# Gate products of the attention stage in eighths of a chunk, one on each side of the turns of the probabilities

## The chip, the cores and the metric

The kernel runs on one core of a Trainium2 chip. The metric is the device time of one execution, in microseconds (us). Its median before the change is 1432.29 us over 3 runs, from 1431.11 to 1432.62.

## The reference

One layer of a hybrid decoder over 256 tokens of width 1024, all in fp32. One projection of the normalized input makes the inputs of three branches and of three gates:

```
h = rms_norm(x, ln1)
z = h @ w_in
zr, z_dil, z_memq, z_gate = jnp.split(z, cut, axis=-1)
y_rwkv = rwkv7_time_mix(zr, ...)            # a recurrence over the tokens
y_dil = dilated_attention(dq, dk, dv, ...)   # 4 heads of each of 3 groups, merged
y_mem = memory_cross_attn(z_memq, mem, ...)  # 4 heads, 256 memory tokens
g = jax.nn.sigmoid(z_gate).reshape(bsz, s, N_BRANCHES, D_MODEL)
mixed = (g[:, :, 0] * (y_rwkv @ p_rwkv) + g[:, :, 1] * (y_dil @ p_dil)
         + g[:, :, 2] * (y_mem @ p_mem))
x = x + mixed @ w_out
x = x + moe_ffn(rms_norm(x, ln2), ...)       # top 4 of 32 experts
```

The change concerns `z_gate`, that is h times the 3072 gate columns of `w_in`, and when its products are issued.

## The kernel before, in words

The five engines run one hand-ordered program each, and semaphores tie them together. The order on TensorE is: projections of the branches (chunks of 256 weight columns, `project`), the attention stage, the recurrence in four rounds of "grams" and levels, a chain over four chunks of the sequence, the output projection, and the expert stage. The weights of the mixer come as chunks of 1 MB through a ring of six slots (SP, line 390); SP loads chunk n + 6 as soon as chunk n is used. The expert weights follow in pieces of 2 MB. Their first loads (`early_loads`, line 1263) wait for `y_done`, which the recurrence's last products on TensorE raise; each later one waits until TensorE has used a slot.

**Gate products.** The gates take 12 chunks (`C_GATE` 22 up to `C_PDIL` 34). One chunk is 2 column halves of 8 products each; a product multiplies a 128x128 weight block by `hT[:, k]`, 128x256, and an fp32 product shows as two instructions in the trace. They need nothing but their chunk and `hT`, so the kernel uses them as filling: `GATE_PLACES` (line 121) says how many quarters of a chunk (4 products, 8 instructions) are issued at each place of the program, in order, and `gate(place)` (line 961) issues them into PSUM bank 0. At the first quarter of a chunk TensorE waits for the chunk's load and for ScalarE to have copied the last chunk out of bank 0 (`gates_out`, line 812). The last quarter raises `proj_done`.

**The attention stage** has 16 units: the 4 heads of the memory attention by the 2 halves of the tokens (units 0 to 7), then the 4 heads of the dilated one (units 8 to 15). A memory unit and a dilated unit have 256 keys, 384 keys (even dilated units) or 768 keys (odd ones). The order for a unit u is:

- TensorE: `scores(u + 1)` (line 986 for a memory unit, 992 for a dilated one), place 0 of the gates, then `attend(u)`: wait for the probabilities of u (`probs_set`), turn them (transposes, line 1005, 2, 3 or 6 of them), place 1 of the gates, wait for the turned probabilities in SBUF (`pt_set`), and multiply them by the values (line 1016 for memory, 1021 for dilated).
- VectorE: for u + 1 the copy or the masked sum out of PSUM (line 583 or 587), the maximum (591) and its scaled negative (592); once ScalarE has the exponentials, the reciprocal (594) and the product that gives the probabilities (595); then the output of the unit before (572).
- ScalarE: exponentials of u (823), the copy of the turned probabilities (828, `pt_set`), then, if a chunk of gates ended at either place of u, its copy out of bank 0 (812). The exponentials of u + 1 come behind these in its queue.

Before the change a memory unit has one quarter at place 0 and nothing at place 1; a dilated unit has nothing at place 0 and one quarter at place 1. Two whole chunks are issued ahead of unit 0 (place `("norms", 0)`), four chunks in the attention stage, six in the recurrence. `gates_out` of ScalarE is called for both places behind the copy of the turned probabilities.

The loop that orders a unit:

```
for u in range(len(UNITS)):
    if u + 1 < len(UNITS):
        scores(u + 1)
    gate(("attention", u, 0))
    attend(u)
```

Of the kernel before, what the change touches and what calls it, by code (L numbers as in the profile page):

```python
# [38 lines left out]
KD = D // P  # L39
# [40 lines left out]
C_RWKV, C_QK, C_V, C_MQ, C_MK, C_MV, C_GATE = 0, 7, 13, 16, 18, 20, 22  # L80
C_PDIL, C_PMEM, C_PRWKV, C_OUT, NMIX = 34, 35, 37, 39, 43
# [16 lines left out]
def unit_keys(unit):  # L98

    return SEQ if unit[0] == "mem" else DG * P * (unit[2] + 1)  # L100
# [17 lines left out]

GATE_PLACES = {("norms", 0): 8}
for _u, _unit in enumerate(UNITS):
    GATE_PLACES["attention", _u, 0] = 1 if _unit[0] == "mem" else 0
    GATE_PLACES["attention", _u, 1] = 1 if _unit[0] == "dil" else 0
for _r in range(4):
    GATE_PLACES["grams", _r] = 1
    for _lv in range(LEVELS - 1):
        GATE_PLACES["level", _r, _lv] = 1 if _r < 3 or _lv < 2 else 0
    GATE_PLACES["inner", _r] = 1 if _r < 3 else 0
assert sum(GATE_PLACES.values()) == 4 * (C_PDIL - C_GATE)  # L130


def gate_quarters(place):

    before = sum(list(GATE_PLACES.values())[:list(GATE_PLACES).index(place)])
    return [divmod(n, 4) for n in range(before, before + GATE_PLACES[place])]

RAW_GATES = sum(n for place, n in GATE_PLACES.items() if place[0] in ("norms", "attention")) // 4  # L140


class Own:
# [201 lines left out]
def mixer(nc, a, g):  # L345
# [374 lines left out]
    def mixer_scalar(act):  # L720
# [22 lines left out]
        for q in (1, 3):  # L743
            act.wait_ge(sem("x_turned"), q + 1)
            for kk in range(2):
                k = 2 * q + kk
# [59 lines left out]
                qk_root(q)  # L806
        def gates_out(place, func):

            for n, quarter in gate_quarters(place):
                if quarter == 3:  # L810
                    act.wait_ge(sem("proj_done"), C_GATE + n + 1)
                    nc.scalar.activation(g.gates[:, 2 * n:2 * n + 2], cut(bank(0), q=2), func) \  # L812
                        .then_inc(sem("gates_out"), 1)

        gates_out(("norms", 0), ACT.Copy)

        for u, unit in enumerate(UNITS):
            n = unit_keys(unit)
            sc = g.sc2[:, u % 2, 0:n]
            s = g.stat[:, 16 + 4 * (u % 2):20 + 4 * (u % 2)]  # L820
            scale = float(P if unit[0] == "mem" else HD) ** -0.5
            act.wait_ge(sem("max_set"), u + 1)
            nc.scalar.activation(sc, sc, ACT.Exp, bias=s[:, 1:2], scale=scale, accum_out=s[:, 2:3]) \
                .then_inc(sem("exp_set"), 1)
            act.wait_ge(sem("probs_turned"), u + 1)
            if u >= 2:
                act.wait_ge(sem("pv_done"), u - 1)
            nc.scalar.activation(g.pt2[:, u % 2, 0:n], bank(6, 2)[:, 0:n], ACT.Copy) \
                .then_inc(sem("pt_set"), 1)
            for place in range(2):  # L830
                gates_out(("attention", u, place), ACT.Copy)

        for q in range(4):
            for i in range(NT):
                n = 2 * q + i
# [4 lines left out]

        act.wait_ge(sem("gates_out"), RAW_GATES)
        nc.scalar.activation(g.gates[:, 0:2 * RAW_GATES], g.gates[:, 0:2 * RAW_GATES], ACT.Sigmoid) \
            .then_inc(sem("raw_gates_set"), 1)
        for r in range(4):
            gates_out(("grams", r), ACT.Sigmoid)
            for lv in range(LEVELS - 1):
                for u in (2 * r, 2 * r + 1):
                    e = u % 2
                    act.wait_ge(sem("level_done"), 2 * LEVELS * r + 2 * lv + e + 1)
                    nc.scalar.activation(g.qxn[:, e].rearrange("p q j n -> p (q j n)"), bank(2 + 3 * e)[:, 0:4 * L],  # L850
                                         ACT.Copy).then_inc(sem("q_updated"), 1)
                gates_out(("level", r, lv), ACT.Sigmoid)
            gates_out(("inner", r), ACT.Sigmoid)
# [7 lines left out]
    def mixer_tensor(pe):  # L861
# [10 lines left out]
        def load_wait(n):  # L872
            pe.wait_ge(g.arrived[(FIRST + n) % LO], 16 * g.nth(n))
# [86 lines left out]

        def gate(place):

            for n, quarter in gate_quarters(place):
                if quarter == 0:
                    load_wait(C_GATE + n)
                    if n == 0:
                        pe.wait_ge(sem("dil_out"), C_GATE - C_QK)
                    else:
                        pe.wait_ge(sem("gates_out"), n)
                w = cut(g.ring(C_GATE + n), k=KD)  # L970
                q, k0 = quarter // 2, KD // 2 * (quarter % 2)
                for k in range(k0, k0 + KD // 2):
                    ins = mm(bank(0)[:, q * SEQ:(q + 1) * SEQ], w[:, k, q * P:(q + 1) * P], hT[:, k],  # L973
                             start=(k == 0), stop=(k == KD - 1))
                if quarter == 3:
                    ins.then_inc(sem("proj_done"), 1)

        def scores(u):
# [17 lines left out]
        def attend(u):  # L996
            kind, h, i = UNITS[u]
            blocks = unit_keys(UNITS[u]) // P
            pe.wait_ge(sem("probs_set"), u + 1)
            if u == 0:  # L1000
                pe.wait_ge(sem("tildes_set"), 1)
            else:
                pe.wait_ge(sem("pt_set"), u)
            for b in range(blocks):
                ins = tr(bank(6, 2)[:, b * P:(b + 1) * P], g.sc2[:, u % 2, b * P:(b + 1) * P], ident)
            ins.then_inc(sem("probs_turned"), 1)
            gate(("attention", u, 1))
            pe.wait_ge(sem("pt_set"), u + 1)
            if u:
                pe.wait_ge(sem("attended"), u)  # L1010
            else:
                pe.wait_ge(sem("dil_out"), C_GATE - C_QK)
            o = bank(1)
            for b in range(blocks):
                if kind == "mem":
                    ins = mm(o[:, 0:P], g.mv[:, b, h * P:(h + 1) * P], g.pt2[:, u % 2, b * P:(b + 1) * P],
                             start=(b == 0), stop=(b == blocks - 1))
                else:
                    gr, kt = b // (i + 1), b % (i + 1)
                    gh = gr * DH + h  # L1020
                    ins = mm(o[64 * (h % 2):64 * (h % 2) + 64, 0:P], g.vtok[:, kt, gh * HD:(gh + 1) * HD],
                             g.pt2[:, u % 2, b * P:(b + 1) * P], start=(b == 0), stop=(b == blocks - 1))
            ins.then_inc(sem("pv_done"), 1)

        gate(("norms", 0))
        scores(0)
# [6 lines that stand above are left out]
        pe.wait_ge(sem("attended"), len(UNITS))  # L1033
        for q, src in enumerate((g.kkT, g.aT, g.kT, g.vT)):
            for i in range(NT):
                n = 2 * q + i
# [95 lines left out]
        for c in range(NCH):  # L1132
            i, cb = c // 2, L * (c % 2)
            cr, ct = slice(cb, cb + L), slice(c * L, (c + 1) * L)
            if c:
                pe.wait_ge(sem("s_set"), c)
                for h in (0, 2, 4, 6, 1, 3, 5, 7):
                    q, hp = h % 2, h // 2
# [7 lines left out]
            for h in range(RH) if c < NCH - 1 else ():  # L1146
                q, hp = h % 2, h // 2
# [7 lines left out]
        for i in range(NT):  # L1155
            for d, rd in enumerate(rows):
                for h in range(RH):
                    q, hp = h % 2, h // 2
# [4 lines left out]
            for h in (0, 2, 4, 6, 1, 3, 5, 7):  # L1163
                q, hp = h % 2, h // 2
# [624 lines left out]
```

## Time and profile before

| what | value |
|---|---|
| median of 3 runs | 1432.29 us |
| the profiled execution, its own time | 1431.18 us |
| its span in the trace | 1429.3 us |
| mean granted TensorE clock | 0.983 |
| TensorE busy | 1316.5 us, 92% of the span |
| VectorE, ScalarE busy | 359.3 us, 302.3 us |
| HBM read over the span | 451.46 MB, 317 GB/s |

Every row of the trace counts from the start of the span, and 1.9 us of the execution's own time lie outside it. A line such as L973 is the line of the kernel's text; PE is TensorE's products, PEld its weight loads, DVE VectorE, ACT ScalarE, SP the engine that issues most loads. In a timeline row the first number is the start, the second is the time from there to the end of the last instruction of the row, and the bracket is the idle time of that engine before it. Products are pipelined, so the rows of TensorE overlap a little: the distance from one start to the next is what a step costs.

### The profile page before, as it was taken

The page shows a single profiled execution, that of the slowest core. Times are in us where ns is not written, and L with a number is a line of the kernel's source. Part 1 is how long each engine was busy: PE and PEld are TensorE (multiplying, and loading weights), DVE is VectorE, ACT ScalarE, POOL GpSimd, SP SyncE. Part 2 cuts the span into 40 slices and gives each one's busy share as a digit, 9 for nine tenths or more (in the row PEclk, how much of TensorE's full clock was granted, in tenths as well). Part 3 has the DMA queues.
Part 4 walks back from the last instruction along what each step waited for, and adds up shares of the span by engine and source line. Part 5 has one row for each costly group of instructions (what it writes and reads, how often), then busy time and mean ns, then how long its engine had stood idle before and what let it go on. Part 6 is the DMA issues. An engine that isn't in the chain of part 4 may idle for free.

```text
span 1429.3 us, 21346 instructions
## 1 busy us (share of the span) xinstructions
PE 1316.5 (92%) x8985; PEld 712.1 (50%) x8985; DVE 359.3 (25%) x832; ACT 302.3 (21%) x494; POOL 29.4 (2%) x62
## 2 busy tenths in 40 slices
PE   7999999999988899999999999999999989998997
PEld 6887877788767733333333333333333333333332
DVE  3336854423343411121112111111111111111211
ACT  2131122421100211221122112211321131112221
POOL 4001000000000000000000000000000000000000
PEclk9999999999978999999999999999999999999999
DMA  8534331112109379999999999999999999999996
GB/s 285 191 118 148 118 118 59 60 61 91 61 30 384 135 301 426 429 427 426 428 428 428 428 428 428 428 429 428 428 428 429 428 428 428 429 428 428 428 428 257
DMA packets 71502, 453.27 MB, mean 317 GB/s; under 512 B 4168, under 2 KB 43164, under 8 KB 46876
## 3 DMA queue, kind: packets, MB, share of 16 engines
q1 hardware_dynamic: 70700, 450.91, 77.0%
q0 software_dynamic: 704, 1.61, 0.3%
q8 instruction: 41, 0.67, 0.2%
q14 instruction: 9, 0.07, 0.0%
q10 hardware_dynamic: 48, 0.01, 0.0%
HBM read 451.46 MB, written 1.05 MB: 317 GB/s over the span
## 4 chain that ended last, share of the span: by engine, by line
PE 80%; DMA 10%; issue 4%; DVE 3%; ACT 2%; POOL 0%; ACTq 0%; DVEq 0%; SPq 0%; POOLq 0%
PE banks L1651 25%; PE banks L1664 14%; PE banks L914 8%; PE banks L973 6%; DMA arena<-w 5%; DMA shared_arena<-w 5%; PE banks L1639 4%; PE banks L1620 3%; PE banks L1674 3%; PE banks L912 2%; PE banks L1208 2%; PE banks L1095 2%; PE banks L1060 1%; ACT arena L1547 1%; PE banks L1185 1%
## 5 line engine op out<-in xcount | busy, mean ns | idle before, releaser
L1651 PE MATMUL banks<-shared_arena 128*64 128x512 f32 x1280 | 294.3, 608 | 3.2 <-DMA shared_arena<-w 2.5
L1472 DVE TENSOR_TENSOR arena<-banks,shared_arena 128x512 f32<-128x512 f32 x64 | 44.0, 687 | 740.8 <-PE banks L1674 740.8
L1651 PEld LDWEIGHTS banks<-shared_arena 128*64 128x64 f32 x1280 | 90.1, 137 | 196.2 <-issue 187.7
L1651 PE MATMUL banks<-arena,shared_arena 128*64 128x512 f32 x768 | 171.6, 595 | 3.1 <-DMA arena<-w 3.1
L1664 PE MATMUL banks<-shared_arena 128*64 128x512 f32 x640 | 146.2, 597 | 16.7 <-DVE arena L1446 11.1
L1547 ACT ACT_TABLE_LOAD x32 | 41.1, 1283 | 482.8 <-PE banks L1651 482.8
L1651 PEld LDWEIGHTS banks<-arena,shared_arena 128*64 128x64 f32 x768 | 53.3, 137 | 117.0 <-issue 109.2
L914 PE MATMUL banks<-arena 128*128 128x256 f32 x480 | 106.6, 384 | 1.2 <-DMA arena<-w_in 1.2
L914 PEld LDWEIGHTS banks<-arena 128*128 128x128 f32 x480 | 92.5, 193 | 16.2 <-issue 2.0
L973 PE MATMUL banks<-arena 128*128 128x256 f32 x384 | 92.5, 386 | 0.8 <-ACT shared_arena L812 0.8
L1664 PE MATMUL banks<-arena,shared_arena 128*64 128x512 f32 x384 | 87.7, 598 | 5.2 <-DVE arena L1446 5.2
L1664 PEld LDWEIGHTS banks<-shared_arena 128*64 128x64 f32 x640 | 46.0, 136 | 86.4 <-issue 74.3
L1674 PE MATMUL banks<-arena 128*128 128x128 f32 x256 | 42.3, 308 | 40.4 <-ACT arena L1547 40.4
L973 PEld LDWEIGHTS banks<-arena 128*128 128x128 f32 x384 | 70.1, 190 | 11.7 <-issue 1.9
L1674 PEld LDWEIGHTS banks<-arena 128*128 128x128 f32 x256 | 35.7, 209 | 69.4 <-ACT arena L1547 66.6
L1639 PE MATMUL banks<-shared_arena 64*128 64x512 f32 x256 | 63.6, 614 | 1.4 <-ACT shared_arena L1562 1.4
L1620 PE MATMUL banks<-shared_arena 128*128 128x64 bf16 x1584 | 54.1, 193 | 1.1 <-DVE shared_arena L1402 1.1
L1620 PEld LDWEIGHTS banks<-shared_arena 128*128 128x128 bf16 x1584 | 53.4, 98 | 1.6 <-DVE shared_arena L1402 1.2
L1664 PEld LDWEIGHTS banks<-arena,shared_arena 128*64 128x64 f32 x384 | 27.1, 136 | 48.1 <-issue 42.4
L1639 PEld LDWEIGHTS banks<-shared_arena 64*128 64x128 f32 x256 | 22.0, 185 | 42.8 <-issue 42.8
L1552 ACT ACT_TABLE_LOAD x32 | 41.1, 1283 | 0.6
L1562 ACT ACTIVATE shared_arena<-banks 128x512 f32<-128x512 f32 x32 | 19.1, 597 | 102.7 <-PE banks L1664 102.7
(322 smaller groups left out, 1143.5 us busy)
## 6 DMA issues: line engine op xcount, KB each, us to landing
shared_arena<-w SPq DMA_DIRECT2D x120, 2048.0 KB, 25.0
arena<-w SPq DMA_DIRECT2D x72, 2048.0 KB, 25.4
arena<-w_in SPq DMA_DIRECT2D x30, 1024.0 KB, 5.2
arena<-w_mem_kv SPq DMA_DIRECT2D x4, 1024.0 KB, 5.0
arena<-w_out SPq DMA_DIRECT2D x4, 1024.0 KB, 5.1
arena<-p_mem SPq DMA_DIRECT2D x2, 1024.0 KB, 5.2
arena<-p_rwkv SPq DMA_DIRECT2D x2, 1024.0 KB, 4.9
arena<-x SPq DMA_DIRECT2D x2, 512.0 KB, 4.2
```

The lines of the kernel that those rows point to most:

```text
L912: ins = mm(o, src[:, k, q * P:(q + 1) * P], w[:, k, :], start=(k == 0), stop=(k == KD - 1))
L914: ins = mm(o, w[:, k, q * P:(q + 1) * P], src[:, k, :], start=(k == 0), stop=(k == KD - 1))
L973: ins = mm(bank(0)[:, q * SEQ:(q + 1) * SEQ], w[:, k, q * P:(q + 1) * P], hT[:, k], start=(k == 0), stop=(k == KD - 1))
L1095: ins = mm(bank(b)[rd, at:at + L], (N, Q)[j], (Q, N)[j], start=True, stop=True)
L1472: tt(cut(g.hb.rearrange("p a n -> p (a n)"), k=8), cut(bank(TURN_BANK[h]), k=8), bias.unsqueeze(2).broadcast_to([P, 8, CAP]), ALU.add).the ...
L1547: nc.scalar.activation(g.hsb[:, h], bank(H_BANK[h]), ACT.Copy, scale=slot_root) \
L1552: nc.scalar.activation(g.hs, g.hg, ACT.Silu, scale=SWIGLU_ALPHA).then_inc(sem("silu_set"), 1)
L1620: ins = mm(bank(GATHER_BANK)[:, k * CAP:(k + 1) * CAP], src[:, i, k * P:(k + 1) * P], g.sel[:, i, :], start=(n == 0 and i == 0), stop=(n = ...
L1639: ins = mm(bank(2 * i + h), g.selT[r, i * P:(i + 1) * P], g.ye[r, :], start=False, stop=True, skip_group_check=True)
L1651: ins = mm(bank(H_BANK[h])[CAP * gr:CAP * gr + CAP, :], g.x_cols[:, k, :], w[:, k % 2, h, gr], start=(k == 0), stop=(k == KD - 1))
L1664: ins = mm(bank(Y_BANK)[CAP * gr:CAP * gr + CAP, :], act_of, w[:, kk, 512 * gr:512 * gr + 512], start=(c == W1C and kk == 0), stop=(c == C ...
L1674: ins = tr(bank(TURN_BANK[h])[:, at:at + P], g.hsb[:, h, 2 * t + two::4], ident)
```

## The change

Each piece of a chunk is now an eighth (2 products, 4 instructions). Each of the 16 attention units gets one eighth at place 0, ahead of the turns, and one at place 1, behind them. All other places get twice as many eighths as they had quarters, which is the same products.

```diff
-GATE_PLACES = {("norms", 0): 8}
+GATE_PLACES = {("norms", 0): 16}
 for _u, _unit in enumerate(UNITS):
-    GATE_PLACES["attention", _u, 0] = 1 if _unit[0] == "mem" else 0
-    GATE_PLACES["attention", _u, 1] = 1 if _unit[0] == "dil" else 0
+    GATE_PLACES["attention", _u, 0] = 1
+    GATE_PLACES["attention", _u, 1] = 1
 for _r in range(4):
-    GATE_PLACES["grams", _r] = 1
+    GATE_PLACES["grams", _r] = 2
     for _lv in range(LEVELS - 1):
-        GATE_PLACES["level", _r, _lv] = 1 if _r < 3 or _lv < 2 else 0
-    GATE_PLACES["inner", _r] = 1 if _r < 3 else 0
-assert sum(GATE_PLACES.values()) == 4 * (C_PDIL - C_GATE)
+        GATE_PLACES["level", _r, _lv] = 2 if _r < 3 or _lv < 2 else 0
+    GATE_PLACES["inner", _r] = 2 if _r < 3 else 0
+assert sum(GATE_PLACES.values()) == 8 * (C_PDIL - C_GATE)
...
-def gate_quarters(place):
+def gate_eighths(place):
 
     before = sum(list(GATE_PLACES.values())[:list(GATE_PLACES).index(place)])
-    return [divmod(n, 4) for n in range(before, before + GATE_PLACES[place])]
+    return [divmod(n, 8) for n in range(before, before + GATE_PLACES[place])]
...
-RAW_GATES = sum(n for place, n in GATE_PLACES.items() if place[0] in ("norms", "attention")) // 4
+RAW_GATES = sum(n for place, n in GATE_PLACES.items() if place[0] in ("norms", "attention")) // 8
...
         def gates_out(place, func):
 
-            for n, quarter in gate_quarters(place):
-                if quarter == 3:
+            for n, eighth in gate_eighths(place):
+                if eighth == 7:
                     act.wait_ge(sem("proj_done"), C_GATE + n + 1)
...
         def gate(place):
 
-            for n, quarter in gate_quarters(place):
-                if quarter == 0:
+            for n, eighth in gate_eighths(place):
+                if eighth == 0:
                     load_wait(C_GATE + n)
...
                 w = cut(g.ring(C_GATE + n), k=KD)
-                q, k0 = quarter // 2, KD // 2 * (quarter % 2)
-                for k in range(k0, k0 + KD // 2):
+                q, k0 = eighth // 4, KD // 4 * (eighth % 4)
+                for k in range(k0, k0 + KD // 4):
                     ins = mm(bank(0)[:, q * SEQ:(q + 1) * SEQ], w[:, k, q * P:(q + 1) * P], hT[:, k],
                              start=(k == 0), stop=(k == KD - 1))
-                if quarter == 3:
+                if eighth == 7:
                     ins.then_inc(sem("proj_done"), 1)
```

## Rows read from the trace of the kernel before

**Rows 1.** The page's busy times, shares and instruction counts of each engine:

```profile
PE 1316.5 (92%) x8985; PEld 712.1 (50%) x8985; DVE 359.3 (25%) x832; ACT 302.3 (21%) x494; POOL 29.4 (2%) x62
```

**Rows 2.** Waits of PE from 205 to 276 us: total us, times, longest us:

```profile
PE banks L1016 <- ACT shared_arena L828: 3.8, 8, 0.5
PE banks L1005 <- DVE shared_arena L595: 2.4, 5, 1.1
```

**Rows 3.** Chain that ended last, from 200 to 285 us, its shares by line:

```profile
by line: PE banks L973 39.9%; PE banks L1021 10.8%; PE banks L1005 8.8%; PE banks L992 8.0%; PE banks L1016 6.7%; PE banks L1040 3.7%; ACT shared_arena L828 3.7%; DVE shared_arena L595 3.4%; PE banks L986 3.1%; ACT shared_arena L838 2.8%; i
```

**Rows 4.** Timeline of one memory unit (start us, us, engine, line):

```profile
212.25 0.36 PEld L1005 LDWEIGHTS banks<-arena,shared_arena 128*128 128x128 f32 x2
212.46 0.38 PE L1005 MATMUL banks<-arena,shared_arena 128*128 128x128 f32 x2
212.88 0.38 ACT L828 ACTIVATE shared_arena<-banks 128x256 f32<-128x256 f32 x1 [2.49 <-PE banks L1005]
213.16 0.50 ACT L823 ACTIVATE shared_arena<-shared_arena,arena 128x256 f32<-128x256 f32 x1
213.32 0.71 PE L1016 MATMUL banks<-shared_arena 128*128 128x128 f32 x4 [0.47 <-ACT shared_arena L828]
...
213.87 0.60 PE L986 MATMUL banks<-shared_arena 128*128 128x256 f32 x2
213.98 0.35 DVE L595 TENSOR_SCALAR shared_arena<-shared_arena,arena 128x256 f32<-128x256 f32 x1
...
214.30 1.89 PE L973 MATMUL banks<-arena 128*128 128x256 f32 x8
...
216.03 0.38 PE L1005 MATMUL banks<-arena,shared_arena 128*128 128x128 f32 x2
```

**Rows 5.** Timeline of unit 0:

```profile
208.84 0.44 PE L1005 MATMUL banks<-arena,shared_arena 128*128 128x128 f32 x2 [0.44 <-DVE shared_arena L595]
...
209.75 0.71 PE L1016 MATMUL banks<-shared_arena 128*128 128x128 f32 x4 [0.47 <-ACT shared_arena L828]
```

**Rows 6.** Timeline of a pair of dilated units, from one odd unit's scores to the next:

```profile
245.69 1.56 PE L992 MATMUL banks<-shared_arena 64*128 64x256 f32 x6
...
247.18 0.55 PE L1005 MATMUL banks<-arena,shared_arena 128*128 128x128 f32 x3
...
247.56 1.89 PE L973 MATMUL banks<-arena 128*128 128x256 f32 x8
...
249.39 0.87 PE L1021 MATMUL banks<-shared_arena 128*64 128x128 f32 x6
...
250.19 0.93 PE L992 MATMUL banks<-shared_arena 64*128 64x128 f32 x6
...
251.39 0.88 PE L1005 MATMUL banks<-arena,shared_arena 128*128 128x128 f32 x6 [0.27 <-DVE shared_arena L595]
...
252.10 1.89 PE L973 MATMUL banks<-arena 128*128 128x256 f32 x8
...
252.30 0.81 ACT L828 ACTIVATE shared_arena<-banks 128x768 f32<-128x768 f32 x1 [1.82 <-PE banks L1005]
...
253.92 1.53 PE L1021 MATMUL banks<-shared_arena 128*64 128x128 f32 x12
...
254.03 0.60 ACT L812 ACTIVATE shared_arena<-banks 128x512 f32<-128x512 f32 x1 [0.92 <-PE banks L973]
...
255.39 1.56 PE L992 MATMUL banks<-shared_arena 64*128 64x256 f32 x6
```

**Rows 7.** Timeline of PE in the last unit, unit 15:

```profile
270.79 0.88 PE L1005 MATMUL banks<-arena,shared_arena 128*128 128x128 f32 x6 [1.13 <-DVE shared_arena L595]
...
273.32 1.53 PE L1021 MATMUL banks<-shared_arena 128*64 128x128 f32 x12
```

**Rows 8.** Stretches (from:to, us, busy us per engine, PEclk, DMA share, GB/s):

```profile
428.00:432.00 4.00, 1.75 (x5) 0.93 (x4) 3.40 (x6) 0.00 (x0) 0.75 (x2) 0.50 0.50 164
...
600.00:800.00 200.00, 186.48 (x1168) 73.23 (x1166) 29.02 (x91) 43.71 (x63) 0.00 (x0) 1.00 1.01 428
```

## The prediction

> **What bounds the kernel now.** I read the page first: TensorE is busy 92% of the span [rows 1], so the question is not which engine has most work but where TensorE still stands still, and whether the change fills that. The table of stretches came next. From the loading of the first expert weights on, the DMA engines are the limit: between 600 and 800 us they are full, at 428 GB/s, while TensorE idles 13.5 of 200 us [rows 8]. That stage does not shorten. But its first loads wait for the recurrence's last products, and its stream begins between 428 and 432 us [rows 8]. So the end follows the mixer: a microsecond won in the attention stage moves everything behind it by one, unless something gives it back. The chain of waits between 200 and 285 us then shows whose time the attention is: products and transposes of TensorE for the most part, and, between them, ScalarE's copy of the turned probabilities (L828, 3.7%) and VectorE's last step of the softmax (L595, 3.4%) [rows 3]. The list of waits prices both: TensorE waits 3.8 us in 8 memory units for L828 and 2.4 us five times for L595 [rows 2]. These are the two waits on either side of which the change puts an eighth.
>
> **How one memory unit goes.** By starts on TensorE [rows 4]: turns at 212.46, products with the values at 213.32 (0.86 later), scores at 213.87 (0.55), the gate quarter at 214.30 (0.43), the next turns at 216.03 (1.73). The period is 3.57 us. The place to look is the 0.86: two turns, then nothing until the copy that started at 212.88 is done.
>
> **What a step costs without a wait.** Three turns take 0.38 us to the next step and six take 0.71 [rows 6], so one is 0.11, and entering the gate products behind them costs 0.05; two turns take 0.27. A gate eighth is half of 1.73, 0.87. The quarter ahead of products with values takes 1.83 (247.56 to 249.39) [rows 6] against 1.73 ahead of turns [rows 4]: entering those costs 0.10. The products with values of a memory unit have as many columns in all as the scores, so 0.43 in a stream; the 0.55 holds 0.12 of restart.
>
> **Memory units, after.** Turns 0.27, eighth and entry 0.97, products 0.43, scores 0.43, eighth 0.87: 2.97 us, 0.60 less. Both covers must hold. The copy starts 0.42 behind the start of the turns and takes 0.38; with 0.05 to the release, the values may be multiplied 0.85 behind that start, and TensorE comes there at 1.24. From the start of the copy to the end of L595 of the next unit it is 1.45 us (212.88 to 214.33) [rows 4], 1.50 with the release. TensorE needs 2.97 - 0.42 = 2.55 to its next turns. So the smaller cover at place 0, halved from 1.73 to 0.87, still leaves 1.05 us. The bounds of the gain: 0.75 if entering costs nothing, and 0.37 if each of the two new boundaries (into the eighth, into the products) costs a whole weight load of 0.18 to 0.19 (two take 0.36) [rows 4] in place of my 0.05 and 0.10. I take 0.60, since its parts come from neighbouring steps of the same stage. From the products of unit 0 to those of unit 7 there are seven such intervals: **4.20 us**. Behind unit 7 the restart of 0.12 goes too: **0.12**.
>
> **Unit 0** loses. Its turns start at 208.84 when the probabilities are there, 0.44 us behind the end of the quarter [rows 5]. Halving the quarter only lengthens that wait to about 1.3 us, and the other eighth stands between turns and values: they start at 208.84 + 0.27 + 0.97 = 210.08 in place of 209.75: **-0.33** (-0.2 to -0.5).
>
> **Ends of chunks.** In memory units 3 and 7 the chunk now ends at place 1. ScalarE, in order, waits behind its copy for the end of the eighth, copies the chunk for 0.60 [rows 6], and only then comes to the exponentials of the next unit. From the start of a quarter to that copy it is 1.93 (252.10 to 254.03) [rows 6], so from the start of an eighth 1.06; the exponentials start some 0.27 + 1.06 + 0.5 = 1.83 behind the start of unit 3's turns, and the next turns can go 1.22 later (213.16 to 214.33, and the release) [rows 4], at 3.05 in place of 2.97. With a restart: **-0.15** (0 to -0.35). In front of unit 8 the dilated scores are longer and hide it. The first eighth of the next chunk needs the copy, done at about 1.33 + 0.60 = 1.93, and comes at 2.10: free.
>
> **Dilated pairs.** From one odd unit's scores to the next it is 9.70 us (245.69 to 255.39) [rows 6]. Of it only little is idle: the scores of the even unit (250.19) end at 251.12 and the odd unit's turns start at 251.39. After the change: scores 1.49, eighth 0.87, three turns 0.38, eighth and entry 0.97, values 0.80, short scores 0.86 (busy 0.93, less the 0.07 by which the long ones' busy time exceeds their step), eighth 0.87. That is 6.24 up to the odd turns, and the softmax needs 5.70 (245.69 to 251.39), so this wait goes. A new one comes: the copy of six turned blocks starts 0.91 behind them and takes 0.81 [rows 6], so the values can start at 1.77 at the earliest, and turns 0.71 with eighth 0.97 reach only 1.68. I take 1.82 with a restart (1.68 to 1.95). Values 1.47. Sum 9.53, a gain of 0.17 a pair (0 to 0.35, and a loss of 0.2 if four new boundaries cost a weight load each), three times: **0.51**. The last pair has no scores behind it, and its wait is 1.13 us [rows 7]. The softmax still needs its 5.70, against 5.38 of work, so the turns start no earlier; but the values follow them after 1.82 in place of 2.53 (270.79 to 273.32) [rows 7]: **0.71** (0.5 to 0.85).
>
> Loads, number of products, VectorE's work and everything behind the attention are the same; SP's ring is six chunks ahead, and no queue is passed. The other places issue the same instructions in the same order: 0.
>
> **Sum:** 4.20 + 0.12 - 0.33 - 0.15 + 0.51 + 0.71 = 5.06 us. The profiled execution would go from 1431.18 to 1426.1. The median of the runs shown is 1.1 above that execution, so I set the forecast at 1432.29 - 5.06 = 1427.2 us, 0.35% less. The terms' bounds alone give a gain of 1.7 to 7.1 us.
>
> **A rule against it.** The weight loads for the turns start at 212.25, 0.21 ahead of the turns, and the next turns start 1.73 behind the start of a gate quarter that is busy for 1.89; all are 128 rows deep [rows 4]. So the weights of the next kind are taken in under the running products. The Trainium skill (TensorE: Matmul & The Clock Gate, Part 3, what overlaps and what doesn't) says that a weight load overlaps running products only where the row groups differ. By that rule every entry of full-height products into others would show a weight load, and the sum would lose most of the gain; the trace disagrees, and I go by the trace.
>
> **Rivals.** (A) *The forecast*: gain 3.5 to 7, 1425.3 to 1428.8. Chance 0.70.
>
> (B) *The dilated half gives nothing*: the eighth behind six turns is too short for the copy of 0.81 us at every odd unit, and the new wait costs what the old one gave. For it: 1.68 against 1.77 is short already by the rows. Against: the old wait was larger. Then only the memory part is left, 4.20 + 0.12 - 0.33 - 0.15, with boundaries dearer than I took them, 0.45 a unit: 2.8 to 3.8 us, 1428.5 to 1429.5, about 1429.0. Chance 0.16.
>
> (C) *Given back by the clock*: behind the attention the granted clock falls to its lower level in places, as 0.50 (1.2 GHz of 2.4) between 428 and 432 us, where TensorE is busy 1.75 of 4 us [rows 8]. Where these stretches fall can change with a shift; each 4 us more of dense work at the lower level costs 2. Two would leave 1 us of gain: 1431.2. Against it: three runs lie within 1.5 us, so such shifts are small from run to run. The wait of 1.3 us in unit 0 does not look dangerous: the expert stage idles 13.5 us in 200 at clock 1.00 [rows 8]. Chance 0.09.
>
> (D) *Slower*: every one of the 32 added boundaries (16 units, one more piece each, in and out) drains the array. An undisturbed set of four value products takes 0.43 and, from a standstill, 0.71 [rows 4], so a drain is 0.28, and with a weight load behind it 0.46. Free boundaries would give about 6.3 us (5.06, 7 times 0.15 in the memory units and 0.15 in unit 0), so it decides from 6.3 / 32 = 0.20 us on; at 0.46 it is 14.7 - 6.3 = 8.4 us slower, 1440.7. Against it: the boundaries seen cost 0.05 and 0.10, and two turns are entered from the gates within 1.73. Chance 0.05.
>
> That the change does not do what it says can be ruled out by count: 16 + 32 + 48 eighths are the 12 chunks.
>
> **Numbers.** A measurement of this kernel tells about 0.2% from no change, 2.9 us; so faster is below 1429.4. A and most of B lie there, with a part of B and C within: faster 0.82, same 0.13, slower 0.05. The range 1425.0 to 1430.3 holds A with the run-to-run spread, B, and little of C; it leaves out D, most of C, and gains over 7.3.
>
> **What would show it.** Waits for L828 fall from 3.8 us to under 0.8; the period of a memory unit is 2.97 us by the starts of its turns, and the values start 1.24 behind them; unit 0's wait grows to 1.3 us; TensorE still waits about 0.1 us at each odd dilated unit for L828, and for L595 only in units 0 and 15; a pair takes 9.5 us; the last values start at about 268.3 in place of 273.32; all later stages shift by 5.1 us, the expert stage at the same 428 GB/s. Wrong would be: a memory period over 3.3 us (boundaries), waits for L595 in units 1 to 14 (place 0 too small), or a shift that shrinks between 280 and 530 us (the clock).

## The result, and the profile after

In the first comparison the changed kernel takes 1418.3 us (median of 4 runs, 1416.7 to 1421.4) against 1432.45 for the kernel before (4 runs, 1431.1 to 1433.4): ratio 0.9904, 95% interval 0.9885 to 0.9924, 13.8 us less by the ratio. Forecast were 5.06 us less and a range of 1425.0 to 1430.3. The time fell by more than twice the forecast and out of the range. Two more comparisons, with 12 runs of the changed kernel each, gave 0.9953 (0.9933 to 0.9973, 6.7 us) and 0.9948 (0.9930 to 0.9967, 7.4 us). So two questions stand: what the change gives in the attention, and what the rest of the first difference was.

The waits of TensorE in the attention of the changed kernel, from 200 to 276 us (total us, times, longest us):

```profile
PE banks L1005 <- DVE shared_arena L595: 1.3, 1, 1.3
```

All eight waits for the turned copy (L828) [rows 2] are gone from the list, and of the five for the softmax (L595) only that of unit 0 is listed. The timeline of the changed kernel, first unit 0 and a memory unit, then the end of a chunk in unit 3, then a pair of dilated units and the last unit:

```profile
207.76 0.44 PE L1005 MATMUL banks<-arena,shared_arena 128*128 128x128 f32 x2 [1.31 <-DVE shared_arena L595]
...
208.90 0.61 PE L1016 MATMUL banks<-shared_arena 128*128 128x128 f32 x4
...
210.64 0.38 PE L1005 MATMUL banks<-arena,shared_arena 128*128 128x128 f32 x2
...
210.86 1.03 PE L973 MATMUL banks<-arena 128*128 128x256 f32 x4
...
211.06 0.38 ACT L828 ACTIVATE shared_arena<-banks 128x256 f32<-128x256 f32 x1 [1.75 <-PE banks L1005]
...
211.51 0.63 PEld L1016 LDWEIGHTS banks<-shared_arena 128*128 128x128 f32 x4
...
211.73 0.61 PE L1016 MATMUL banks<-shared_arena 128*128 128x128 f32 x4
...
213.47 0.38 PE L1005 MATMUL banks<-arena,shared_arena 128*128 128x128 f32 x2
...
217.38 0.61 PE L1016 MATMUL banks<-shared_arena 128*128 128x128 f32 x4
...
217.58 0.60 ACT L812 ACTIVATE shared_arena<-banks 128x512 f32<-128x512 f32 x1 [0.48 <-PE banks L973]
...
218.32 1.10 PE L973 MATMUL banks<-arena 128*128 128x256 f32 x4
...
219.31 0.44 PE L1005 MATMUL banks<-arena,shared_arena 128*128 128x128 f32 x2
...
220.45 0.61 PE L1016 MATMUL banks<-shared_arena 128*128 128x128 f32 x4
...
239.65 1.56 PE L992 MATMUL banks<-shared_arena 64*128 64x256 f32 x6
...
241.14 1.13 PE L973 MATMUL banks<-arena 128*128 128x256 f32 x4
...
242.11 0.49 PE L1005 MATMUL banks<-arena,shared_arena 128*128 128x128 f32 x3
...
246.03 0.82 PE L1005 MATMUL banks<-arena,shared_arena 128*128 128x128 f32 x6
...
246.88 0.81 ACT L828 ACTIVATE shared_arena<-banks 128x768 f32<-128x768 f32 x1 [2.44 <-PE banks L1005]
...
247.75 1.53 PE L1021 MATMUL banks<-shared_arena 128*64 128x128 f32 x12
...
249.21 1.56 PE L992 MATMUL banks<-shared_arena 64*128 64x256 f32 x6
...
264.47 0.88 PE L1005 MATMUL banks<-arena,shared_arena 128*128 128x128 f32 x6
...
266.25 1.53 PE L1021 MATMUL banks<-shared_arena 128*64 128x128 f32 x12
```

Read against [rows 4 to 7]: the period of a memory unit is 213.47 - 210.64 = 2.83 us (it was 3.57); nothing stands between an eighth and the products with values, which start 0.87 behind it; unit 0 waits 1.31 and its values come 1.14 behind its turns (it was 0.91); behind the chunk that ends in unit 3 the turns come 0.99 behind the start of the eighth in place of 0.86, and from unit 3's values to unit 4's it is 3.07; a pair takes 9.56 (9.70), with the values 1.72 behind six turns and 0.06 behind the end of their copy (246.88 + 0.81 = 247.69); in the last unit they come 1.78 behind them (2.53).

Cut at the same steps, the two profiled executions differ so:

| from, to | before | after | difference |
|---|---|---|---|
| start to unit 0's turns | 208.84 | 207.76 | -1.08 |
| to the values of unit 7 (memory units) | 26.50 | 21.79 | -4.71 |
| to the turned tokens, L1040 (dilated units) | 39.91 | 38.62 | -1.29 |
| to the sums of the normalization, L1175 | 137.33 | 134.89 | -2.44 |
| to the mix, L1185 | 18.31 | 16.69 | -1.62 |
| to the output projection, L1208 | 19.46 | 16.77 | -2.69 |
| to the routing, L1610 | 38.30 | 37.62 | -0.68 |
| from there to the end of the span | 940.6 | 940.8 | +0.1 |

So 6.00 us are won in the attention; 1.08 lie ahead of it, where no instruction was changed, and 7.43 behind it, between 380 and 490 us: from 205 to 380 us the granted clock is 1.00 in both, and from the turns of unit 0 to the start of the chain over the chunks (L1139) the two differ by 5.98, the attention's part alone. The stretch from 380 to 520 us of both (busy us per engine, granted clock of TensorE, DMA share, GB/s); before:

```profile
380.00:520.00 140.00, 122.27 (x744) 89.02 (x744) 51.74 (x108) 11.56 (x31) 6.61 (x11) 0.84 0.50 190
```

and after:

```profile
380.00:520.00 140.00, 122.47 (x793) 86.41 (x793) 52.82 (x113) 16.57 (x39) 5.96 (x10) 0.90 0.56 213
```

The granted clock is a mean of two levels, 1.2 and 2.4 GHz: at 0.84 it stood at the lower one for 32% of these 140 us, at 0.90 for 20%.

### The profile page after: what moved, and what is told of

Its sections match the earlier page's. It is cut to its first block, busy times and chain, and to the rows that moved or that the text cites. A ratio compares the mean times of both kernels' runs of the same rounds, so it can differ in the third digit from the quotient of the medians.

```text
span 1414.9 us, 21346 instructions
## 1 busy us (share of the span) xinstructions
PE 1306.3 (92%) x8985; PEld 706.2 (50%) x8985; DVE 359.3 (25%) x832; ACT 302.6 (21%) x494; POOL 29.4 (2%) x62
## 4 chain that ended last, share of the span: by engine, by line
PE 80%; DMA 10%; issue 4%; DVE 2%; ACT 2%; POOL 0%; ACTq 0%; DVEq 0%; SPq 0%; POOLq 0%
PE banks L1651 26%; PE banks L1664 14%; PE banks L914 8%; PE banks L973 6%; DMA arena<-w 5%; DMA shared_arena<-w 5%; PE banks L1639 4%; PE banks L1620 3%; PE banks L1674 3%; PE banks L912 2%; PE banks L1208 2%; PE banks L1095 2%; PE banks L1060 1%; ACT arena L1547 1%; PE banks L1185 1%
## 5 line engine op out<-in xcount | busy, mean ns | idle before, releaser
L1674 PE MATMUL banks<-arena 128*128 128x128 f32 x256 | 42.3, 308 | 40.4 <-ACT arena L1547 40.4
L1674 PEld LDWEIGHTS banks<-arena 128*128 128x128 f32 x256 | 35.7, 209 | 69.4 <-ACT arena L1547 66.6
```

Of the source, the lines that this page charges most:

```text
L1674: ins = tr(bank(TURN_BANK[h])[:, at:at + P], g.hsb[:, h, 2 * t + two::4], ident)
```

## The experiments

**The changed kernel again.**

> The changed kernel once more. Of the 14.4 us between the two profiled executions 1.1 lie ahead of the attention, 6.0 in it and 7.3 behind it, where the granted clock fell less. If the clock's part were chance of one execution, this one's profile would lose a different time behind the attention, anywhere from 0 to 10 us more or less than 7.3; if it belongs to the kernel, the stages behind the attention give 7.3 again within 1 us, and the median is again 1416 to 1420.

1420.9 us (12 runs, 1414.5 to 1424.3), ratio 0.9953. The attention's two parts repeat to 0.01 us, 21.79 and 38.62. From the start of L1175 (404.28) to the expert loop's first turned products (L1674, 509.25) it is 105.0 us here and 103.2 in the first profile of the same kernel, and unit 0's turns start at 208.96 in place of 207.76. So 1.2 and 1.7 us moved without any edit: chance of the execution. The stages of the table from L1040 to the routing give 4.0 us of the 7.4 in this profile, and 0.8 in that of the third comparison below. Beside it the kernel before had 35 runs from 1422.4 to 1433.7, median 1427.9.

**The kernel before again.**

> The kernel before, against itself. If the clock's part is chance of each execution, this profile shows the attention at 66.41 us again to 0.05, the stages behind it at other lengths than in the first profile of the same kernel, and the ratio holds 1.000. If the clock belonged to the kernel, the stages behind the attention would repeat within 1 us.

1428.0 us (12 runs, 1422.9 to 1433.5), ratio 1.0007 (0.9989 to 1.0025). Its memory part is 26.50 and its dilated part 39.91 again; but its output projection starts 16.77 behind the mix in place of 19.46, and the first expert's turned products (L1674) at 514.12 in place of 520.89, of which 0.97 came ahead of the attention. From L1040 to the routing it is 209.3 us, 4.1 less than in the first profile of this kernel and 3.4 less than in the changed kernel's third (212.6). The same stretch as above, in this profile of the unchanged kernel:

```profile
380.00:520.00 140.00, 121.48 (x816) 89.38 (x816) 54.91 (x118) 15.59 (x37) 6.60 (x11) 0.89 0.53 203
```

The unchanged kernel shows 0.84 once and 0.89 once, and 6.8 us between the two, where the first pair of profiles had 8.5 us besides the attention.

**Each half alone.** Memory units only:

```diff
-    GATE_PLACES["attention", _u, 1] = 1
+    GATE_PLACES["attention", _u, 1] = 1 if _unit[0] == "mem" else 2
```

(with place 0 at 1 for memory units and 0 for dilated ones)

> Only the 8 memory units are split, the dilated units have both eighths behind the turns as before. Theory of covered waits: from the turns of unit 0 to the values of unit 7 it is 21.8 us, as in the changed kernel, in place of 26.5, and the dilated part keeps its 39.9: 4.7 us less in the attention. Rival, that the gain of the memory units is part of the clock: the same 4.7 would not stand at a full clock. For the whole the rest is the clock's: 1420 to 1428.

Ratio 0.9963 (0.9942 to 0.9984), 1423.0 us; memory part 21.79, dilated part 39.80. Five waits for the softmax, four of them in dilated units, stand as before:

```profile
PE banks L1005 <- DVE shared_arena L595: 3.2, 5, 1.3
```

Dilated units only, the memory units with 2 at place 0 and 0 at place 1:

> Only the 8 dilated units are split, the memory units have both eighths ahead of the turns as before. Theory of covered waits: the dilated part takes 38.6 us in place of 39.9, of it 0.7 to 0.9 in the last pair, the memory part keeps its 26.5. For the whole 1431 if the clock behind the attention stays as before, down to 1423 if any shift brings the clock's gain.

Ratio 1.0003 (0.9985 to 1.0021), 1427.7 us; memory part 26.50, dilated part 38.72, and the eight waits for the copy are back:

```profile
PE banks L1016 <- ACT shared_arena L828: 3.8, 8, 0.5
```

The two halves add up: from unit 0's turns to L1040 the first wins 4.82 and the second 1.19, for 6.00 together. The second is too small to be seen in a whole time.

**The later stages put back to where they were.** The change with 16 products more between attention and recurrence:

```diff
+        for _f in range(4):
+            for k in range(4):
+                mm(bank(5)[:, 0:SEQ], ident, hT[:, k], start=True, stop=True)
         pe.wait_ge(sem("attended"), len(UNITS))
```

> The changed kernel with 16 more products of 128x128 by 128x256 into an unused bank between the attention and the recurrence, 6.9 us of dense work at full clock, so that all later stages stand where they stood before the change. Theory A, the clock's gain comes with a denser attention: it stays, and the median is 1418.3 + 6.9 = 1425.2. Theory B, it hangs on where in time the sparse stages behind the attention fall: they fall where they fell before, the gain of 7.3 is lost, and the median is 1432 or so. Theory C, chance: single runs scatter over both.

1428.2 us (12 runs, 1423.1 to 1433.1), ratio 1.0002. The attention with them takes 66.96 us, 6.55 more than without, and the median is 7.2 above that of the changed kernel of the same comparison. A and B miss as worded, as both started from 1418.3 and took 7.3 us of the first difference for something to keep or to lose. The later profiles show nothing to keep: the runs lie where the attention's 66.96 against 66.41 puts them, and scatter over 10 us. That is theory C.

**Which of the two waits needs the cover?** Memory units with both eighths behind the turns, dilated units with both ahead:

```diff
-    GATE_PLACES["attention", _u, 0] = 1
-    GATE_PLACES["attention", _u, 1] = 1
+    GATE_PLACES["attention", _u, 0] = 0 if _unit[0] == "mem" else 2
+    GATE_PLACES["attention", _u, 1] = 2 if _unit[0] == "mem" else 0
```

> Memory units with both eighths behind the turns, dilated units with both ahead of them. Theory, that only the wait for the turned copy must be covered in the memory units and that the softmax has 1 us to spare: the period stays 2.83 us, unit 0 waits 2.2 us, its values start 1.96 behind its turns, and from there to the values of unit 7 it is 23.4 with some 0.8 for the chunk that ends later in unit 3. Rival, that both waits need a cover of their own: a wait for L595 in every unit, 25 us or more. Dilated part: the wait for the copy comes back in every unit, 0.7 behind three turns and 1.1 behind six, 11.3 us a pair in place of 9.56, 45.5 in place of 38.6.

Memory part 23.47, dilated part 44.43, in one execution; 45.5 was expected of the latter. The waits of this kernel from 200 to 278 us:

```profile
PE banks L1021 <- ACT shared_arena L828: 5.9, 8, 0.9
PE banks L1005 <- DVE shared_arena L595: 3.2, 2, 2.3
```

and three steps of its timeline:

```profile
212.18 1.89 PE L973 MATMUL banks<-arena 128*128 128x256 f32 x8
...
215.00 1.89 PE L973 MATMUL banks<-arena 128*128 128x256 f32 x8
...
221.48 0.44 PE L1005 MATMUL banks<-arena,shared_arena 128*128 128x128 f32 x2 [0.88 <-DVE shared_arena L595]
```

The memory period is 2.82 with nothing ahead of the turns. So in these units only the wait for the copy needed cover; the eighth that stays ahead is of use where a chunk ends: there ScalarE copies the chunk before it comes to the exponentials, and without it the turns of unit 4 wait 0.88. In the dilated units it is the reverse of the kernel before, and dearer: the copy is waited for in all eight, up to 0.9 us.

**Unit 0 filled.**

```diff
-    GATE_PLACES["attention", _u, 0] = 1
+    GATE_PLACES["attention", _u, 0] = 2 if _u == 0 else 0 if _u == 3 else 1
```

> The changed kernel with two eighths ahead of the turns in unit 0 and none there in unit 3. Theory: the wait of 1.31 us in unit 0 takes the eighth for nothing (0.44 left), and unit 3 needs none, since the softmax has 1.05 to spare against 0.87: from the turns of unit 0 to the values of unit 7 it is 20.9 in place of 21.8, and the attention 59.5. Rival: unit 3 waits for L595, and 0.2 to 0.9 comes back. The whole: 0.9 less than the changed kernel, below what the clock's scatter lets one see.

Memory part 20.95, attention 59.57; the wait of unit 0 is down to what it was before the change:

```profile
PE banks L1005 <- DVE shared_arena L595: 0.4, 1, 0.4
```

1419.1 us (12 runs, 1414.8 to 1427.4), ratio 0.9957 (0.9939 to 0.9975): the 0.84 us are sure in the trace and out of reach of the times.

**Two eighths beside the turned tokens.** The edit of the last kernel, and:

```diff
+GATE_PLACES["tokens", 0] = GATE_PLACES["tokens", 1] = 1
...
-        GATE_PLACES["level", _r, _lv] = 2 if _r < 3 or _lv < 2 else 0
+        GATE_PLACES["level", _r, _lv] = 2 if _r < 3 or _lv < 1 else 0
...
+        gate(("tokens", 0))
         pe.wait_ge(sem("attended"), len(UNITS))
...
+        gate(("tokens", 1))
         pe.wait_ge(sem("tok_out"), 8)
```

> As the last one, and two eighths more are moved: one ahead of the wait for the last attention output, one ahead of the wait for the turned tokens, taken from level 1 of round 3. Waits of 0.39 and 0.69 us are covered there, so from the values of unit 15 to the first products of the grams it is 8.6 us in place of 7.8; the recurrence up to its last round loses 1.73 of products, and gives back up to 0.95 where level 1 of round 3 has no cover now: the mixer ends 0 to 0.9 sooner than in the last kernel.

From unit 0's turns to the chain it is 167.51 us, against 169.02 in the last kernel, 169.85 in the changed one and 175.83 before. The recurrence lost 2.07 us, more than the 1.73 of products, and no wait came in level 1 of round 3: its cover had covered nothing. This beats the expected 0 to 0.9. The times, 1421.3 us (8 runs, 1414.2 to 1422.8), ratio 0.9959 (0.9937 to 0.9981), do not tell it from its neighbours.

**Does the clock follow TensorE's idleness?** Products without use in the waits behind the attention of the changed kernel:

```diff
+        def keep_busy(b, n):
+            for _ in range(n):
+                mm(bank(b)[:, 0:P], ident, ident, start=True, stop=True)
...
+                keep_busy(7, 4)
                 pe.wait_ge(sem("s_set"), c)
...
+        keep_busy(2, 9)
         pe.wait_ge(sem("y_rwkv_set"), 2)
```

and in the same way 3, 10, 11, 11 and 4 at the five other places.

> The changed kernel with 128x128 by 128x128 products of the identity, whose results nobody reads, in the waits of the sparse stages behind the attention: 4 ahead of each of three waits of the chain, 3, 10, 9 and 11 ahead of the waits of the normalization and the mix, 11 and 4 in the routing, some 0.21 us each and each sum shorter than its wait. Theory, that the clock falls because TensorE idles there and that this is what scatters the runs: the mean granted clock rises from 0.987 to 0.993 or more, the scatter of single runs falls from 3 us (standard deviation) to under 1.5, and the median is 1410 to 1416 in place of 1420. Rival, that the clock there is not the kernel's doing: clock and scatter stay, and the median is 1420 to 1421.

1413.5 us (6 runs, 1411.3 to 1416.0), ratio 0.9901 (0.9874 to 0.9929), mean granted clock 0.993 to 0.997 in its six runs where the changed kernel had 0.983 to 0.992. The stretch:

```profile
380.00:520.00 140.00, 133.42 (x908) 98.46 (x906) 52.91 (x114) 16.57 (x39) 5.97 (x10) 0.94 0.56 214
```

TensorE is 133 us busy in place of 122, and the clock is at 0.94, as in the next kernel, which has the same products; the eleven profiles without them have 0.84 to 0.92. The difference is clearest from 380 to 412 us, where the chain stands: 1.00 in the two, 0.68 to 0.91 in the eleven. That part has its 64x64 products in all of them, so such products alone do not lower the clock. From 414 on it falls in the filled kernel too, first behind a wait of 2.36 us (for L621) that was left unfilled, later also at the routing, where the waits left are about 0.3 us. So idleness is shown to matter in the chain; what sets the clock everywhere is not shown. The products are not free: the step to the routing is 39.4 us against 36.8 to 38.3. There eleven of them take 5.04 us at the lower clock, for a wait of 2.7. From the chain's first products to those of its outputs it is 14.2 us, against 17.3 and 17.4 in the first profiles before and after.

> The same products in the kernel with unit 0 filled and two eighths moved to the turned tokens, whose mixer ends 2.3 us sooner than the changed kernel's at full clock. Theory: 2.3 below the run with them in the changed kernel, 1408 to 1414. Rival: 1418 to 1419, with the scatter as before.

1414.9 us (6 runs, 1407.7 to 1415.8), ratio 0.9898 (0.9866 to 0.9931). Its mixer reaches the chain at 167.55 against 169.89, but the medians do not show it: they are 1.4 apart the other way, with six runs each; only at equal clock (below) is it 2.2 us. That the scatter falls below 1.5 us did not come true: 1.7 in the one, over 3 in the other.

**The changed kernel a third time,** beside these two.

> The changed kernel a third time, beside the others on the same chip. If the first comparison's 0.9904 was the clock's chance in few runs, the ratio is 0.9965 less the sharper memory period, 0.9945 to 0.9975, as in the second comparison (0.9953); if it was the kernel's, 0.990.

1420.5 us (12 runs, 1415.0 to 1425.9), ratio 0.9948, inside the first of the two expectations. Its attention is 60.41 us once more.

**All runs by clock.** Each run lists its time and its mean granted clock, so (1 - clock) x time is what its clock held back. Over all 186 runs of the kernels here, each kernel with a level of its own, the time rises by 0.79 us for each such us, and single runs lie 1.2 us about that line. By it, 77 runs of the kernel before and the others differ so, as found and at equal clock:

| kernel | runs | difference of means | at equal clock |
|---|---|---|---|
| changed, first comparison | 4 | -8.7 | -6.9 (1.3) |
| changed, second | 12 | -6.7 | -5.6 (0.8) |
| changed, third | 12 | -7.0 | -5.7 (0.8) |
| memory units only | 12 | -5.0 | -4.9 (0.8) |
| dilated units only | 12 | +0.4 | -0.8 (0.8) |
| changed, later stages put back | 12 | +0.7 | +0.4 (0.8) |
| unit 0 filled | 12 | -6.9 | -6.3 (0.8) |
| unit 0 and tokens filled | 8 | -6.8 | -8.3 (0.9) |
| kernel before again | 12 | +0.6 | +0.1 (0.8) |
| changed, waits filled | 6 | -13.9 | -3.3 (1.3) |
| unit 0 and tokens filled, waits filled | 6 | -14.5 | -5.5 (1.2) |

In brackets is half the 95% interval. The traces show at full clock: 6.0 us won for the change, 4.8 and 1.2 for its halves, 0.55 lost with the later stages put back, 6.8 and 8.3 won in the two filled kernels (from unit 0's turns to the chain). The right column agrees with them within its intervals. The last two rows show the price of the products without use: at equal clock they make their kernels 2 to 3 us longer, if the 0.79 holds as far as their higher clocks, and the clock more than pays it back. That these two would differ by 2.3 us came true at equal clock alone.

## Why the prediction was wrong

**The mechanism held.** Both waits shrank or went as foretold, the gain came through to the end, and the expert stage stood as it was at 428 GB/s. By its terms:

- Memory units, 0.60 each foretold: 0.74 each. The step mis-sized is the price of a boundary: from turns to the eighth 0.05 and from the eighth to the values 0.10 were taken, and both cost nothing that shows (0.22 for two turns, 0.87 for the eighth). That is 1.0 us in seven units, and nearly the whole difference between 5.06 and 6.00; the measured 0.74 lies at the prediction's own bound of 0.75 for free entries. Rival D is out: it needed 0.20 a boundary, and the dearest, beside products of 64 rows or 64 columns, cost about 0.10. The rule set against the forecast is contradicted too: the weights for the values load from 211.51, under an eighth that started at 210.86, and the products follow at 211.73 without a gap.
- Unit 0: -0.33 foretold, -0.23 measured; the wait 1.31 against about 1.3. The end of a chunk: -0.15 foretold; from unit 3's values to unit 4's it is 3.07 (217.38 to 220.45) in place of 2.83, -0.24. Of it 0.07 stands ahead of the next chunk's first eighth, which was foretold as free.
- Dilated pairs: 0.17 foretold, 0.14 measured. The values stand 1.72 behind six turns, where I took 1.82; in exchange the eighth ahead of turns takes 0.97, as it is entered from the scores of 64 rows, where I had 0.87. The last unit: 0.71 foretold, 0.75 measured. In the odd units the wait of about 0.1 us for the copy is there as foretold, too short for the list: the copy ends at 247.69 and the values start at 247.75. In the last unit a wait for the softmax is left, as foretold: its turns start 1.15 behind the eighth (263.32), in place of 0.97. Rival B is out by its price: the dilated part gives 1.29 us, not nothing.

**The step that failed** stands under rival C: "three runs lie within 1.5 us, so such shifts are small from run to run". Later runs of the same kernel spread from 1421.1 to 1433.7 (standard deviation 3.0). The baseline of 1432.29, which I took for the kernel's time, was at the upper end of that spread, and the profile on which I built stood at a granted clock of 0.84 between 380 and 520 us, the lowest of the thirteen profiles, shared with that of the later stages put back. I had priced the clock as a loss only, and left out that the changed kernel might as well find a higher one: the range had 2.2 us on that side, which the terms' own upper bound of 7.1 us used up, and the spread of single runs is 12. Of the 14.4 us between the first two profiles 6.0 are the attention's; 1.1 and 7.4 stand in stages with no edit, and a second profile of the unchanged kernel finds 6.8 there by itself. Against the two larger groups of runs the change gives 6.7 and 7.4 us, at the upper end of rival A.

**What stays open.** Of 89 later runs of the kernel before, 8 reach the 1431.11 of the first group's shortest; all four of that group do. For independent draws that is too rare, so the runs of that group were probably not independent, or another condition held. The three later comparisons ran on three chips, and the kernel before has means of 1427.7, 1426.7 and 1427.9 us on them, so a difference between chips does not show there; on which chip the first group ran is not on record. No run here tells the cause.

## What to carry to other kernels

A wait on either side of a short step is filled by splitting the filling work, and which side needs it is read by one sum a side: in the memory units here the copy of 0.38 us needed it and the softmax, with 1 us to spare, only where another task stood ahead of it in ScalarE's queue. Where a profile shows stretches at the lower clock, a handful of runs is no baseline and one profile is one draw: compare the stages that stand at full clock (they repeat to 0.01 us), and let the range hold the clock's part on both sides. Idle stretches can then cost more than their length, and even products without use can pay: 7 us here.

## What was unexpected of the hardware

Identical code took 105.0 us in one profile and 103.2 in another between the same two steps of the changed kernel, and 108.3 and 102.2 in the kernel before (L1175 to L1674), at granted clocks of 0.84 to 0.90. The lower clock stood in stages in which TensorE waits 0.8 to 2.7 us at a time; filling most of those waits raised the mean clock of a run from about 0.987 to 0.995 and gave 7 us beyond the change, net of what the filling costs. The Trainium skill (TensorE: Matmul & The Clock Gate, Part 1) says that how many products run slow differs from run to run of the same kernel, since the moment of the change does not start with the kernel. The runs agree that it differs, with mean granted clocks of 0.982 to 0.990 and 12.6 us in 1430 from the shortest run of the unchanged kernel to the longest; the reason no run here shows. Small products entered between large ones at no visible cost in the memory units. The Trainium skill (TensorE: Matmul & The Clock Gate, Part 3, what overlaps and what doesn't) would have a weight load wait for running products unless the row groups differ; the trace disagrees, and in this kernel weights for turns, eighths and values, all 128 rows deep, were taken in under them, at 2.83 us a unit with no gap.
